# First gather of the expert stage in two parts, by token block

## The diff under test

The positions, their keys and the one-hots of block 0 are computed from the mask of block 0 alone, by a function positions(t) on VectorE; block 1 follows when its mask is there. The first gather is split in the same way (gather_first): the products of block 0 for both halves are placed around the last router half, and those of block 1 stand behind the positions of block 1. Since both parts add into one bank each, a product with a column of zeros opens each of the two banks. The transposes and router halves of block 0, and the position product of block 0, are placed inside the last output product, out_product(1, 1). Two banks change places (LG, XT), and GpSimd writes the zero column at the start. The weight loads, the loop of jobs and all bytes moved are unchanged.

```diff
@@ -259,7 +259,8 @@
         O = bank[7]
         TR = [bank[3:5], bank[5:7]]
         OUT = [[bank[0], bank[2]], [bank[1], bank[0]]]
-        LG = [bank[7], bank[1]]
+        LG = [bank[7], bank[2]]
+        XT = [bank[3:5], [bank[5], bank[3]]]
         POS = bank[1]
         GU = bank[6:8] + bank[0:2]
         Y = bank[2:4]
@@ -301,6 +302,7 @@
             sem(n) for n in ("route_mm", "logit_ready", "wexp_ready", "mask_ready", "pos_mm",
                              "comb_ready", "jobs_ready"))
         combT_mm, combT_ready = sem("combT_mm"), sem("combT_ready")
+        oneh_first = sem("oneh_first")
         oneh_ready, onew_ready, gather_mm, xgT_ready, onewT_mm, onewT_ready, sel_ready = (
             sem(n) for n in ("oneh_ready", "onew_ready", "gather_mm", "xgT_ready",
                              "onewT_mm", "onewT_ready", "sel_ready"))
@@ -479,6 +481,7 @@
 
             pool.dma_start(tab[:, :], table[:, :]).then_inc(line_parts_in, 16)
             pool.dma_start(oh, one_hot[:, :]).then_inc(line_parts_in, 16)
+            link(nc.gpsimd.memset(zero[:, :], 0.0))
             nc.gpsimd.memset(nhalf[:, :], -0.5).then_inc(consts, 1)
             nc.gpsimd.memset(ones[:, :], 1.0).then_inc(consts, 1)
             link(nc.gpsimd.memset(ident[:, :], 0.0))
@@ -991,7 +994,7 @@
 
                 dve.wait_ge(x1T_mm, TT * b + t + 1)
                 nc.vector.tensor_tensor(x1T[:, 4 * b:4 * b + 4, t * P:(t + 1) * P],
-                                        TR[t][b][:, :].rearrange("p (b s) -> p b s", b=4),
+                                        XT[t][b][:, :].rearrange("p (b s) -> p b s", b=4),
                                         g2[:, 4 * b:4 * b + 4].unsqueeze(2).to_broadcast([P, 4, P]),
                                         ALU.mult).then_inc(x1T_ready, 1)
 
@@ -1027,14 +1030,22 @@
             x1_norm(0)
             dve.wait_ge(consts, 7)
             top_experts(0)
+
+            def positions(t):
+
+                dve.wait_ge(pos_mm, t + 1)
+                link(nc.vector.scalar_tensor_tensor(key[:, t, 0:NE], POS[:, t * NE:(t + 1) * NE], 1.0, mask[:, t, :],
+                                                    ALU.add, ALU.mult))
+                k2 = key[:, t, 0:2].unsqueeze(2).to_broadcast([P, 2, SLOTS])
+                io = iota_s[:, :].unsqueeze(1).to_broadcast([P, 2, SLOTS])
+                return nc.vector.tensor_tensor(oneh[:, t, :].rearrange("p (a s) -> p a s", a=2), io, k2, ALU.is_equal)
+
             x1_sum(1, 1)
+            positions(0).then_inc(oneh_first, 1)
             x1_gain(1, 1)
             top_experts(1)
             x1_norm(1)
-
-            dve.wait_ge(pos_mm, 1)
-            link(nc.vector.scalar_tensor_tensor(key[:, :, 0:NE], POS[:, 0:TT * NE].rearrange("p (t e) -> p t e", t=TT), 1.0,
-                                                mask[:, :, :], ALU.add, ALU.mult))
+            positions(1).then_inc(oneh_ready, 1)
 
             def one_hot_of(job):
                 k2 = key[:, :, bass.ds(2 * job, 2)].unsqueeze(3).to_broadcast([P, TT, 2, SLOTS])
@@ -1046,7 +1057,6 @@
                 return nc.vector.tensor_tensor(sel[:, :], sel_base[:, :],
                                                sel_pair[:, bass.ds(pair, 1)].to_broadcast([96, 2 * SLOTS]), ALU.is_equal)
 
-            one_hot_of(0).then_inc(oneh_ready, 1)
             select(0).then_inc(sel_ready, 1)
             for turn in range(1, TURNS):
                 last = nc.vector.tensor_scalar(key[:, :, turn * NE:(turn + 1) * NE], key[:, :, 0:NE],
@@ -1256,7 +1266,7 @@
                     mix_transposes(0)
                     mix_transposes(1)
 
-            def out_product(t, d, between=None):
+            def out_product(t, d, between):
 
                 ps, c = OUT[t][d][:, :], N_IN + d
                 cols = slice(t * P, (t + 1) * P)
@@ -1269,18 +1279,17 @@
                     pe.wait_ge(mixT_ready, MIX_GROUPS * t + g + 1)
                     for kk in MIX_BLOCKS[g]:
                         last = mm(ps, mixT[:, kk, cols], ring[:, dense_buf(c), kk, :], kk == 0, kk == KB - 1)
-                        if kk == 2 and between is not None:
-                            between()
-                    if g == 1 and (t, d) == (1, 1):
-                        router(0, 0)
-                        router(0, 1).then_inc(route_mm, 1)
+                        if kk in between:
+                            between[kk]()
                 last.then_inc(out_mm, 1)
 
             def x1_transpose(t, b):
                 pe.wait_ge(x1_ready, TT * b + t + 1)
                 pe.wait_ge(mixT_ready, MIX_GROUPS * t + MIX_GROUPS)
+                if (t, b) == (1, 1):
+                    pe.wait_ge(x1T_ready, 1)
                 for kk in range(4 * b, 4 * b + 4):
-                    last = nc.tensor.transpose(TR[t][b][:, (kk % 4) * P:(kk % 4 + 1) * P], xres[:, t, block_cols(kk)], ident[:, :])
+                    last = nc.tensor.transpose(XT[t][b][:, (kk % 4) * P:(kk % 4 + 1) * P], xres[:, t, block_cols(kk)], ident[:, :])
                 last.then_inc(x1T_mm, 1)
 
             def router(t, b):
@@ -1290,24 +1299,46 @@
                 return last
 
             mix_transposes(MIX_GROUPS - 1)
-            out_product(0, 0)
+            out_product(0, 0, {})
             for g in range(MIX_GROUPS):
                 mix_transposes(MIX_GROUPS + g)
-            out_product(1, 0)
-            out_product(0, 1, lambda: x1_transpose(0, 0))
-            x1_transpose(1, 0)
-            out_product(1, 1, lambda: x1_transpose(0, 1))
+            out_product(1, 0, {})
+            out_product(0, 1, {2: lambda: x1_transpose(0, 0), 5: lambda: x1_transpose(1, 0)})
+
+            def first_router():
+
+                router(0, 1).then_inc(route_mm, 1)
+
+            def first_positions():
+
+                pe.wait_ge(consts, 4)
+                pe.wait_ge(mask_ready, 1)
+                mm(POS[:, 0:NE], tri[:, :], mask[:, 0, :]).then_inc(pos_mm, 1)
+
+            out_product(1, 1, {0: lambda: x1_transpose(0, 1), 2: lambda: router(0, 0), 3: first_router, 6: first_positions})
+
+            def gather_first(b, t):
+
+                pe.wait_ge(h2_ready, t + 1)
+                pe.wait_ge(oneh_ready if t else oneh_first, 1)
+                if t == 0:
+                    mm(XG[b][:, :], ones[:, :], zero[:, :].bitcast(BF)[:, 0:1].to_broadcast([P, CH]), True, False)
+                for kk in range(4 * b, 4 * b + 4):
+                    last = mm(XG[b][:, (kk % 4) * P:(kk % 4 + 1) * P], h2[:, t, block_cols(kk)], oneh[:, t, :], False, t == 1 and kk == 4 * b + 3)
+                return last
+
+            router(1, 0)
             x1_transpose(1, 1)
-            router(1, 0)
+            gather_first(0, 0)
             router(1, 1).then_inc(route_mm, 1)
-
-            pe.wait_ge(consts, 4)
+            gather_first(1, 0)
             pe.wait_ge(mask_ready, TT)
-            mm(POS[:, 0:NE], tri[:, :], mask[:, 0, :])
             mm(POS[:, NE:2 * NE], ones[:, :], mask[:, 0, :], True, False)
             mm(POS[:, NE:2 * NE], tri[:, :], mask[:, 1, :], False, True)
             mm(POS[:, 2 * NE:3 * NE], ones[:, :], mask[:, 0, :], True, False)
             mm(POS[:, 2 * NE:3 * NE], ones[:, :], mask[:, 1, :], False, True).then_inc(pos_mm, 1)
+            for b in range(2):
+                gather_first(b, 1).then_inc(gather_mm, 1)
 
             def gather_half(b):
                 for kk in range(4 * b, 4 * b + 4):
@@ -1316,10 +1347,6 @@
                                   t == 0, t == TT - 1)
                 last.then_inc(gather_mm, 1)
 
-            pe.wait_ge(h2_ready, TT)
-            pe.wait_ge(oneh_ready, 1)
-            gather_half(0)
-            gather_half(1)
             pe.wait_ge(comb_ready, TT)
             for t in range(TT):
                 last = nc.tensor.transpose(QT[0:NE, (2 + t) * P:(3 + t) * P], comb[:, t, 0, :], ident[:, :])
```

## The program it belongs to

```
x = x + einsum('bsd,de->bse', mix, w_out)                 # output projection, 1024 x 1024
h = rms_norm(x, ffn_norm_g)
logits = (h @ router_w + router_b)                        # 32 experts
top_vals, top_idx = lax.top_k(logits, 4); top_w = softmax(top_vals)
combine = sum(one_hot(top_idx, 32) * top_w[..., None], axis=1)
for e in range(32):
    gu = h @ w_gate_up[e] + b_gate_up[e]                  # 1024 x 2048
    gate, up = minimum(gu[:, ::2], 7), clip(gu[:, 1::2], -7, 7)
    y = ((up + 1) * gate * sigmoid(gate * 1.702)) @ w_down[e] + b_down[e]
    out = out + combine[:, e:e+1] * y
return x + out
```

## The kernel as it stood

| what | value |
|---|---|
| time, median of 3 runs | 1194.79 us (1194.69 to 1197.32) |
| time of the profiled execution | 1194.67 us |
| its span | 1192.9 us |
| PE busy | 1094.9 us (92%) |
| DVE busy | 333.1 us (28%) |
| ACT busy | 248.5 us (21%) |
| POOL busy | 73.4 us (6%) |
| HBM read | 440.69 MB |
| mean DMA rate over the span | 371 GB/s |
| chain that ended last | PE 66%, DMA 27%, issue 2% |

### Its profile

How to read it: one execution, slowest core, us unless ns; L and a number is a source line. 1 busy time by engine, 2 the same in 40 slices (tenths; PEclk the granted TensorE clock), 3 DMA queues, 4 the chain that set the end, 5 groups by cost and what they waited for, 6 DMA issues and landing times.

```text
span 1192.9 us, 13759 instructions
## 1 busy us (share of the span) xinstructions
PE 1094.9 (92%) x5153; PEld 526.9 (44%) x5153; DVE 333.1 (28%) x777; ACT 248.5 (21%) x479; POOL 73.4 (6%) x126
## 2 busy tenths in 40 slices
PE   6899998989998999898989898989898989898988
PEld 5688887554343424343424343434342424243433
DVE  5567766133121212121212120202020202121212
ACT  5686764101010101010101010101010101010101
POOL 4622501000000000000000000000000000000000
PEclk8999999989999999999999999999999999999999
DMA  9834543948999999999999999999999999999995
GB/s 305 274 124 160 177 129 135 411 155 346 396 427 429 430 426 429 430 430 425 430 430 429 425 431 430 427 427 430 430 425 429 430 430 425 430 430 429 426 430 218
DMA packets 47889, 442.14 MB, mean 371 GB/s; under 512 B 5308, under 2 KB 6504, under 8 KB 22936
## 3 DMA queue, kind: packets, MB, share of 16 engines
q1 hardware_dynamic: 46400, 437.37, 88.2%
q0 software_dynamic: 1392, 4.38, 1.3%
q10 hardware_dynamic: 72, 0.06, 0.0%
HBM read 440.69 MB, written 1.10 MB: 370 GB/s over the span
## 4 chain that ended last, share of the span: by engine, by line
PE 66%; DMA 27%; issue 2%; POOL 1%; DVE 1%; ACT 1%; SPq 1%; POOLq 0%; ACTq 0%
PE bank L1356 39%; DMA ring<-in_expert_w_gate_up 26%; PE bank L1134 23%; PE bank L1385 1%; PE bank L1139 1%; PE bank L1377 1%; DMA ring<-in_w_in 1%; SPq L408 1%; POOL ss L535 1%; POOL rs L536 1%; DMA bt<-bias_line 0%; ACT ring_r L587 0%; DVE va L966 0%; PE bank L1283 0%; ACT e L670 0%
## 5 line engine op out<-in xcount | busy, mean ns | idle before, releaser
L1356 PE MATMUL bank<-ring,r_k 128*64 128x512 f32 x3040 | 690.8, 606 | 72.8 <-DMA ring<-in_expert_w_gate_up 65.5
L1356 PEld LDWEIGHTS bank<-ring,r_k 128*64 128x64 f32 x3040 | 235.0, 139 | 496.2 <-issue 494.3
L1082 DVE TENSOR_TENSOR xres<-xres,bank 128x512 f32<-128x512 f32 x68 | 46.7, 687 | 396.6 <-PE bank L1134 396.6
L1088 DVE TENSOR_SCALAR gates<-bank 128x256 f32<-128x256 f32 x64 | 27.2, 424 | 306.2 <-PE bank L1356 306.2
L1134 PE MATMUL bank<-ring_r,xres_r 128*128 128x512 f32 (+1 forms) x416 | 104.8, 394 | 3.8 <-ACT ring_r L587 3.8
L769 ACT ACTIVATE pT<-bank 128x256 f32<-128x256 f32 x16 | 6.1, 383 | 421.4 <-PE bank L1399 421.4
L1134 PEld LDWEIGHTS bank<-ring_r,xres_r 128*128 128x128 f32 x416 | 75.7, 192 | 19.4 <-issue 5.4
L1134 PEld LDWEIGHTS bank<-pT,yb 128*128 128x128 f32 x544 | 68.7, 202 | 14.0 <-issue 13.0
L1134 PE MATMUL bank<-pT,yb 128*128 128x128 f32 x544 | 73.1, 290 | 1.0 <-DVE pT L1042 1.0
L778 ACT ACTIVATE r_qb<-bank 128x512 f32<-128x512 f32 x32 | 19.1, 597 | 246.6 <-PE bank L1356 246.6
L1134 PE MATMUL bank<-r_qb,pT 128*128 128x512 f32 x128 | 63.5, 618 | 0.8 <-ACT r_qb L778 0.8
(11 more groups left out here) (174 smaller groups left out, 599.1 us busy)
## 6 DMA issues: line engine op xcount, KB each, us to landing
ring<-in_expert_w_gate_up SPq DMA_DIRECT2D x126, 2048.0 KB, 17.1
ring<-in_expert_w_down SPq DMA_DIRECT2D x64, 2048.0 KB, 17.1
ring<-in_w_in SPq DMA_DIRECT2D x11, 2048.0 KB, 9.0
bt<-bias_line POOLq DMA_DIRECT2D x16, 256.0 KB, 3.8
ring<-in_w_out SPq DMA_DIRECT2D x2, 2048.0 KB, 8.3
ring<-in_w_in SPq DMA_DIRECT2D x3, 1024.0 KB, 7.9
r_hq<-in_x SPq DMA_DIRECT2D x2, 512.0 KB, 4.0
xres<-in_x SPq DMA_DIRECT2D x2, 512.0 KB, 7.4
```

The source lines that it names most:

```text
L1082: nc.vector.tensor_tensor(xs, xs, Z[t][:, :], ALU.add).then_inc(scat_read, 1)
L1088: nc.vector.tensor_scalar(gate_c[:, n % 2, :], src[:, 0], LIMIT, None, ALU.min).then_inc(gate_ready, 1)
L1356: last = nc.tensor.matmul(ps[half, :], lhsT[:, k0 + r, half], chunk_row(m + a, r, c0, first), start=opens and r == 0, stop=closes and r == ...
```

## Measured

Run time stayed within half a per cent, down by 0.22%.

The changed kernel takes 1191.53 us (median of 16 runs, 1190.21 to 1193.21), the kernel before 1194.5 us (16 runs, 1193.23 to 1197.32). The ratio is 0.9978, with a 95% interval of 0.9971 to 0.9985: 2.6 us faster (1.8 to 3.5), clear of the noise but less than 0.3%. The two medians are 2.97 us apart, which lies within that interval. The profiled execution of the changed kernel took 1191.28 us, with a span of 1189.6 us.

The account below looks back on a forecast made before the run. The prediction took weight transfers near 430 GB/s to bound the loop of jobs, so only TensorE's time ahead of it could gain. It summed -2.97 + 0.95 to about -2.0 us, giving 1192.8 us, range 1191.4 to 1194.7 us.

Parts of the forecast that it names:

- the loop of jobs is bound by its transfers: Behind the first gather: weight transfers near 430 GB/s set the pace, so TensorE's gain before job 0's first slice carries through.
- half of the gather leaves the path: Behind the one-hots: the split takes away the eight gather products of block 0, 2.97 us.
- the price of 0.37 us for every product: In the first gather: 16 products in 5.94 us, each priced at 0.37 us.
- 1.0 us is given back ahead of the second logits: Before the last router half: added products and last transposes put the second logits at 247.9 us, 1.0 us later.
- in series at 1.75 us: Ahead of the last router half: four gather products (1.5 us) and an opening product of zeros (about 0.25 us).
- the logits of block 0 come 1.6 us earlier: In the last output product: block 0's logits come 1.6 us earlier than 241.80 us; one router half costs 0.94 us.
- the one-hots of block 1 cost the same: Behind the second mask at 249.7 us: one-hots at 250.9 against 249.94 us, with the 0.74 us normalization still between.
- The sum: Ahead of the loop of jobs: -2.97 + 0.95 = about -2.0 us, or 0.17%.
- within 0.3%: Whole kernel: the case that its time changes by no more than 0.3% either way, chance 0.84.

## Afterwards

### Why the prediction was right, and which terms it mis-sized

The main cause of the measured outcome is the split itself: eight of the sixteen gather products left the stretch behind the one-hots of block 1, and the gather there shrank from 5.94 us to 3.33 us. With the products put back behind the one-hots and the rest of the change kept, the gather took 5.36 us and the kernel ran as before (ratio 0.9997, interval 0.9988 to 1.0006). With the split kept and the router halves, transposes and positions of block 0 put back late, the gain stayed (0.9981, against 0.9978 for the whole change).

The prediction was 1192.8 us, 2.0 us less than before, in a range of 1191.4 to 1194.7 us. The changed kernel took 1191.53 us, close to the lower end. The mechanism held, and two terms of the sum were mis-sized, with errors of opposite sign: what the gather saves was put 0.35 us too high, and what is given back ahead of it about 0.7 us too high. That the sum of the terms in the traces (2.36 us) lies so near to 2.0 us is in part luck.

- That the loop of jobs is bound by its transfers and passes on one for one what TensorE wins before its first slice: right. In the traces the first slice ended 3.50 us earlier (261.55 against 265.05 us) and the last long wait for weights began 3.43 us earlier. From the bias products of job 0 to that wait it was 879.8 to 880.4 us in the traces of all six kernels, whatever had been won or lost ahead of them. 1.14 us of the 3.50 us is a head start that the profiled run had before the second output product, from which the lengths below are counted. It is scatter: over six traces that product started between 218.33 and 219.63 us, at 218.33, 218.51, 219.53 and 219.63 us in four kernels that share everything ahead of it.
- That half of the gather leaves the path, 2.97 us: right in kind, too large. Counted to the gain that follows, it fell from 5.97 to 3.35 us, 2.62 us. The step that failed is the price of 0.37 us for every product, a mean over a stretch in which the clock changed. These rows of single microseconds (window, length, busy time and count of PE, PEld, DVE, ACT and POOL, then the granted clock, DMA share, GB/s) are of the kernel before, then of the changed one:

```profile
247.00:248.00 1.00, 0.00 (x0) 0.00 (x0) 0.86 (x6) 0.32 (x1) 0.00 (x0) 0.78 0.92 393
...
253.00:254.00 1.00, 1.00 (x6) 1.00 (x6) 0.05 (x1) 0.00 (x0) 0.00 (x0) 0.50 0.00 0
254.00:255.00 1.00, 1.00 (x9) 1.00 (x8) 0.64 (x1) 0.00 (x0) 0.00 (x0) 0.80 0.00 0
255.00:256.00 1.00, 1.00 (x11) 0.94 (x10) 0.00 (x0) 0.00 (x0) 0.00 (x0) 1.00 0.00 0
```

```profile
249.00:250.00 1.00, 0.79 (x6) 0.82 (x7) 0.90 (x8) 0.00 (x0) 0.00 (x0) 0.87 0.89 377
250.00:251.00 1.00, 1.00 (x6) 1.00 (x6) 0.93 (x8) 0.00 (x0) 0.00 (x0) 0.50 0.98 418
...
253.00:254.00 1.00, 0.49 (x3) 0.28 (x4) 0.25 (x1) 0.98 (x2) 0.00 (x0) 0.92 0.00 0
```

  Before, the granted clock was 0.50 from 247.6 to 254.4 us, so most of the gather ran at 1.2 GHz and its end at 2.4 GHz. In the changed kernel it was 0.50 from 249.75 to 253.2 us, over about six of the eight products left. In the kernel before, five products at half clock took from 251.29 to 253.42 us, from start to start, 0.43 us each, and five at full clock from 254.56 to 255.74 us, 0.24 us each. By the starts about ten of the sixteen products ran at half clock before and six of eight after. So the eight that left were four at either price, 4 x 0.43 + 4 x 0.24 = 2.7 us. The four products ahead of the last router half ran at 1.00 and took 0.93 us from their start to the start of what follows, 0.23 us each.
- That 1.0 us is given back ahead of the second logits: the largest miss, and on the safe side. Counted from the second output product these logits came 0.41 us later (27.87 against 27.46 us). Of this, 0.32 us came before the last sum of x1 (24.38 against 24.06 us): by the starts of the instructions about 0.2 us at the second transposes of block 0, which had to wait for their sum, and about 0.1 us at the position product and the router halves placed apart. From the last sum to the logits it was 3.49 against 3.40 us, so the first gather products and the product of zeros cost 0.09 us net. The prediction put them in series at 1.75 us and saw only part of that covered. What it overlooked is that the diff also moves the first router half of block 1 ahead of the last transposes, into a wait of 0.78 us that TensorE had for the last sum of x1. The wait for the gain of x1 (244.23 to 244.92 us), in which this half had run, is then free for the gather products, and the last router half started at 245.18 us. No run has that move alone, so its share is read from the traces and not measured as a time.
- That the logits of block 0 come 1.6 us earlier: right in size (241.80 - 219.47 = 22.33 us before, 239.15 - 218.33 = 20.82 us after, 1.5 us), and worth nothing here, as the kernel with block 0 put back late showed.
- That the one-hots of block 1 cost the same: nearly. From the second logits to the start of the gather it was 3.16 us before and 3.01 us after, 0.15 us less, since VectorE now makes them for one block at a time (0.29 against 0.42 us).
- The sum: -2.62 + 0.41 - 0.15 = -2.36 us, where -2.0 us was predicted. Both are within 0.3%, and the measured ratio of 0.9978 is 2.6 us.

The clock has a part of its own. In these traces TensorE's granted clock is at one of two levels, 0.50 or 1.00 of 2.4 GHz, and products of constants in TensorE's waits held it at 1.00 in both kernels. They took the last eight products of the changed kernel from 3.31 to 2.12 us, and the sixteen of the kernel before from 5.93 to 4.01 us (ratio 0.9989, 0.9980 to 0.9997). By the section "Part 1: The HAM clock gate" of the page TensorE: Matmul & The Clock Gate, in the Trainium skill, "the default state is throttled, and activity releases the throttle"; the traces agree, as the clock fell behind waits of TensorE and stayed at 1.00 where they were filled. So of the 2.6 us that the gather shrank, 1.9 us (4.01 - 2.12) is the work taken away at full clock, and about 0.7 us is time at half clock that the shorter gather no longer spent. That the clock alone made the gain is ruled out: the gather put back whole, with its clock at 0.50 over much of it as before, lost all of it.

### What to carry to other kernels

Where a reduction waits for the last of several independent parts, run the products of the early parts in the waits of TensorE ahead of that last part, and price them by what they add beyond those waits (here at most 0.26 us for four products of 0.23 us each and the product of zeros), not by their own length. Look in the diff for what left such a wait, as the room may come from there. Price what is left behind the last part by the clock that is granted there: the same product cost 0.43 us at half clock and 0.24 us at full clock, and a mean over a stretch in which the clock changes is right for neither. Moving the early part earlier still brought nothing here: it saved a wait of 0.23 us for the mask of block 0 and cost about 0.3 us inside the output products, and the kernel with block 0 placed late reached the second logits within 0.01 us of the same time.

### What the runs showed of the hardware that was not expected

The clock fell after waits of under 1 us each. With the gather whole and block 0 placed early, TensorE was idle for 0.78 us before the last router half, and the granted clock was 0.50 by 246 us; with four gather products in that wait it stayed at 1.00 until 249.75 us. In the kernel before it fell at about 247.6 us, 0.7 us into a wait, after another wait of 0.78 us that had ended at 244.28 us. Filling the waits of the changed kernel with 7 products of constants (0.22 us each) delayed nothing that the trace shows: the position products of block 1 started 0.05 us behind their mask and the gather 0.15 us behind its one-hots, against 0.06 and 0.14 us without them. With the clock held up, VectorE became the one that ends last, and TensorE waited 1.10 us for the last gain.
